# Expert products with tokens stationary and weights moving, the prompt in f32 on four column groups

## Chip, cores and metric

One core of a Trainium2 chip runs the whole program. The metric is device time in microseconds, from one launch; lower is better. The engines named are TensorE (PE, its weight loads PEld), VectorE (DVE), ScalarE (ACT), GpSimd (POOL) and SyncE (SP), which here only issues transfers.

## What is computed

One layer of a hybrid trunk for two groups of tokens, 256 prompt tokens and 1024 sample tokens of width 1024: a modulated norm, an input projection, attention and a long convolution, an output projection, and then the part that the change is in, a mixture of 16 experts with a hidden width of 2816. Each expert chooses its own tokens, 128 of the sample and 32 of the prompt:

```python
def expert_choice_ffn(x, w_router, w1, w3, w2):
    cap = EC_FACTOR * n // N_EXPERTS
    top_aff, top_idx = lax.top_k(aff.T, cap)
    xe = xf[top_idx]
    hid = jax.nn.silu(jnp.einsum('ecd,edf->ecf', xe, w1)) * jnp.einsum('ecd,edf->ecf', xe, w3)
    ye = jnp.einsum('ecf,efd->ecd', hid, w2) * top_aff[..., None].astype(xf.dtype)
    out = jnp.zeros_like(xf).at[top_idx.reshape(-1)].add(ye.reshape(-1, d))
```

The result is scaled by the modulation `g2`, added to the residual, and both streams get a final norm. All inputs and outputs are f32. The weights of the experts are 16 x 3 x 1024 x 2816 numbers, 553.6 MB, and each is read once.

## The kernel before

The program is a row of phases with a barrier between them: filters and modulation, projection, attention, convolution, output projection and routing, and `experts`. Every engine has a queue of its own that runs in the order of its code; semaphores join them. The order is written by hand.

In `experts`, the weights come in 66 chunks for each expert, 44 of w1 and w3 in turn and 22 of w2, each of 128 partitions by 1024 f32 (512 KB, eight tiles of 128x128). The class `Stream` carries them: SP loads chunk c into one of 11 raw slots once the split of chunk c-11 is done (`load`), ACT rounds it to fp32r in one of 6 slots (`split_hi`, L122) once PE has used the chunk that stood there, and DVE makes the remainder (`split_lo`, L126). ACT runs 4 chunks ahead in its code and DVE 3. `ready` is PE's wait for a chunk.

PE multiplies with the weights stationary and the tokens moving, in three terms of the split: the high part of a weight tile meets 320 columns (160 tokens high, 160 tokens low, L2856), its low part 160 columns (tokens high, L2855 and L2858). So a tile is two weight loads and two matmuls, and the low-token columns are added by ACT and DVE (L2711, L2810). SiLU is on ACT (L2706), the product and the remainder of the hidden rows on POOL (L2606, L2608). The hidden rows come out with the features on partitions, as the second product wants them. The second product gives y with features on partitions; per 128 features ACT and DVE combine and scale it (L2646 to L2648, L2743, L2745) and PE turns it back (L2848 for the sample, L2849 for the prompt). ACT applies the gates to the token rows, and POOL adds them to the residual in memory by an indexed transfer. The next expert's tokens are gathered by POOL and turned by PE (L2839) in the middle of the second product. In the last expert, rows that no later expert changes are loaded, normed and stored as ten bulk tiles (L2773) beside the products; the last rows follow at the end.

Other lines that the prediction uses, all of the stages before: L1096 is the modulation product in f32. Its eight matmuls have 2 stationary and 256 moving columns and write at partition 32q, q = 0 to 3 in turn:

```python
for k in range(KT):
    mm = pe.matmul(pa[32 * (k % 4):32 * (k % 4) + 2, 0:256], sc[:, k, :], wa[n % RA][:, k * 256:(k + 1) * 256],
                   start=(k < 4), stop=(k >= 4))
```

L1103 is an f32 product of the whole array with 2 moving columns. L1173 to L1175 are the three split terms of the filter stage, 512 moving columns in fp32r; L1182 and L1183 continue their sum with one stationary row. L1858 to L1860 are three split terms of the convolution, 512 moving columns.

## Time and profile before

| | us |
|---|---|
| runs | 3610.70, 3619.19, 3621.85 |
| median | 3619.19 |
| the profiled execution's own time | 3610.13 |
| its span, first to last instruction | 3608.1 |
| expert stage, first to last product | 1367.47 to 3588.32 |
| PE busy | 3368.8 (93%) |
| DVE busy | 2358.1 (65%) |
| ACT busy | 1923.4 (53%) |
| POOL busy | 878.8 (24%) |
| memory traffic | 790.60 MB, mean 219 GB/s |

The profile is of one execution, and its time lies at the low end of the runs shown. A matmul's record shows its whole way through the array, so neighbours overlap: what a matmul costs in a dense stretch is the distance between starts. An f32 operand and an fp32r operand both read "f32" in the shapes.

### The profile page before, as it was taken

What the parts mean: (1) busy time and instruction counts of PE and PEld (TensorE: products, weight loads), DVE (VectorE), ACT (ScalarE), POOL (GpSimd) and SP (SyncE); (2) the same over time, 40 slices, a digit from 0 to 9 for tenths busy, and PEclk for the clock granted to TensorE, in tenths of its full rate; (3) what the DMA queues carried; (4) which work ended last, traced back from release to release, by engine and by line L of the source; (5) the groups of instructions that cost most, each with busy time, mean ns of one, the idle gap of its engine ahead of it and who ended that gap; (6) DMA issues with size and microseconds to landing.
All of it is one profiled execution on the core that took longest, in us unless ns stands there. A gap on an engine that the chain in (4) does not pass through costs nothing.

```text
span 3608.1 us, 59368 instructions
## 1 busy us (share of the span) xinstructions
PE 3368.8 (93%) x23359; PEld 3137.9 (87%) x23359; DVE 2358.1 (65%) x3142; ACT 1923.4 (53%) x3184; POOL 878.8 (24%) x1124
## 2 busy tenths in 40 slices
PE   4867999899898958999999999999999999999997
PEld 2545888788787848999999999999999999999997
DVE  6764233177665466677777777777777777777776
ACT  2223222166212226666666676676676666666675
POOL 1330100011441223232132132232232232232231
PEclk8978999999999979999999999999999999999998
DMA  3545332243865237888888788788878888888785
GB/s 137 198 157 208 112 110 92 91 132 120 290 234 191 92 134 237 261 268 260 257 265 261 257 264 260 259 260 264 262 258 263 263 256 263 264 257 259 258 308 184
DMA packets 223953, 790.60 MB, mean 219 GB/s; under 512 B 28365, under 2 KB 32857, under 8 KB 219452
## 3 DMA queue, kind: packets, MB, share of 16 engines
q1 hardware_dynamic: 205356, 721.17, 60.5%
q0 software_dynamic: 18320, 65.65, 6.5%
q8 instruction: 185, 3.03, 0.3%
q14 instruction: 92, 0.75, 0.1%
HBM read 729.46 MB, written 57.26 MB: 218 GB/s over the span
## 4 chain that ended last, share of the span: by engine, by line
PE 60%; DVE 2%; ACT 0%; issue 0%; POOL 0%; DMA 0%; ACTq 0%; POOLq 0%; DVEq 0%
PE exp_ps L2856 27%; PE exp_py L2856 14%; PE exp_ps L2858 10%; PE exp_py L2858 5%; PE exp_ps L2855 2%; PE exp_ps L2839 1%; DVE exp_lo L126 0%; PE exp_py L2855 0%; PE exp_pr L2848 0%; PE exp_pp L2849 0%; DVE g_pick L2429 0%; DVE g_pick L2428 0%; DVE g_pick L2431 0%; DMA exp_xp<-hidden_rows,exp_next_q 0%; DVE exp_xb L2773 0%
## 5 line engine op out<-in xcount | busy, mean ns | idle before, releaser
L2856 PE MATMUL exp_ps<-exp_xt,exp_hi 128*128 128x320 f32 x5632 | 1444.0, 342 | 2.5 <-DVE exp_xt L2738 1.3
L126 DVE TENSOR_TENSOR exp_lo<-exp_raw,exp_hi 128x1024 fp32r<-128x1024 f32 x1056 | 1368.2, 1328 | 80.2 <-ACT exp_hi L122 77.3
L122 ACT ACTIVATE exp_hi<-exp_raw 128x1024 fp32r<-128x1024 f32 x1056 | 1117.5, 1059 | 429.7 <-PE exp_py L2858 231.5
L2858 PE MATMUL exp_ps<-exp_xt,exp_lo 128*128 128x160 f32 x4928 | 1163.2, 236 | 0.0
L2856 PEld LDWEIGHTS exp_ps<-exp_xt,exp_hi 128*128 128x128 f32 x5632 | 1009.2, 189 | 3.9 <-DVE exp_xt L2738 1.7
L2858 PEld LDWEIGHTS exp_ps<-exp_xt,exp_lo 128*128 128x128 f32 x4928 | 940.4, 191 | 0.0
L2856 PE MATMUL exp_py<-exp_hid,exp_hi 128*128 128x320 f32 x2816 | 757.5, 350 | 0.0
L2858 PE MATMUL exp_py<-exp_hid,exp_lo 128*128 128x160 f32 x2688 | 634.2, 236 | 0.0
L2606 POOL TENSOR_TENSOR exp_hd<-exp_sl,exp_s 128x160 f32<-128x160 f32 x352 | 284.7, 809 | 1021.8 <-ACT exp_sl L2706 1021.7
L2856 PEld LDWEIGHTS exp_py<-exp_hid,exp_hi 128*128 128x128 f32 x2816 | 528.7, 188 | 1.2
L2858 PEld LDWEIGHTS exp_py<-exp_hid,exp_lo 128*128 128x128 f32 x2688 | 513.8, 191 | 0.0
L2810 DVE TENSOR_TENSOR exp_s<-exp_ps,exp_cpy 128x320 f32<-128x320 f32 x352 | 172.7, 491 | 386.5 <-ACT exp_cpy L2711 386.5
L2608 POOL TENSOR_TENSOR exp_hid<-exp_hd,exp_hid 128x160 fp32r<-128x160 f32 x352 | 203.0, 577 | 352.5 <-ACT exp_hid L2702 352.5
L2711 ACT ACTIVATE exp_cpy<-exp_ps 128x320 f32<-128x320 f32 x352 | 153.6, 436 | 212.4 <-PE exp_ps L2856 210.9
L2855 PE MATMUL exp_ps<-exp_xt,exp_lo 128*128 128x160 f32 x704 | 193.2, 274 | 0.0
L503 PE MATMUL proj_bank<-proj_hh,proj_hi 128*128 128x512 f32 (+1 forms) x480 | 170.8, 356 | 2.0 <-DVE proj_lo L126 2.0
L504 PE MATMUL proj_bank<-proj_hl,proj_hi 128*128 128x512 f32 (+1 forms) x480 | 170.6, 355 | 0.0
L505 PE MATMUL proj_bank<-proj_hh,proj_lo 128*128 128x512 f32 (+1 forms) x480 | 170.2, 355 | 0.0
L362 ACT ACTIVATE proj_xr<-proj_bank 128x256 f32<-128x256 f32 (+1 forms) x44 | 19.9, 462 | 225.4 <-PE proj_bank L505 225.4
L2743 DVE SCALAR_TENSOR_TENSOR exp_ye<-exp_py,g_mod,exp_cy 128x128 f32<-128x128 f32 x128 | 44.8, 350 | 141.4 <-ACT exp_cy L2648 141.2
L2855 PEld LDWEIGHTS exp_ps<-exp_xt,exp_lo 128*128 128x128 f32 x704 | 131.8, 187 | 0.0
L2702 ACT ACTIVATE exp_hid<-exp_hd 128x160 fp32r<-128x160 f32 x352 | 113.1, 321 | 31.5 <-POOL exp_hd L2606 31.5
(430 smaller groups left out, 4490.1 us busy)
## 6 DMA issues: line engine op xcount, KB each, us to landing
exp_raw<-in_w SPq DMA_DIRECT2D x1056, 512.0 KB, 4.6
hy_table<-in_basis_s POOLq DMA_DIRECT2D x64, 512.0 KB, 5.5
carry_tiles<-in_w_ada SPq DMA_DIRECT2D x24, 1024.0 KB, 5.5
proj_raw<-in_w_in SPq DMA_DIRECT2D x24, 512.0 KB
filt_raw<-in_kbasis_s SPq DMA_DIRECT2D x18, 512.0 KB
spectrum_s<-filt_spec SPq DMA_DIRECT2D x34, 256.0 KB, 2.1
carry_flex<-spectrum_s SPq DMA_DIRECT2D x16, 512.0 KB, 3.8
features<-proj_xr SPq DMA_DIRECT2D x12, 512.0 KB, 3.0
```

The source lines that it names most:

```text
L122: act.activation(self.hi[:, c % self.ns, :], self.raw[:, c % self.nr, :], ACT.Copy).then_inc(self.hi_done, 1)
L126: dve.tensor_tensor(self.lo[:, c % self.ns, :], self.raw[:, c % self.nr, :], self.hi[:, c % self.ns, :].bitcast(F32), ALU.subtract).then_i ...
L503: pe.matmul(out, whi, hh[:, k, c0:c0 + w], start=(k == 0), stop=False)
L504: pe.matmul(out, whi, hl[:, k, c0:c0 + w], start=False, stop=False)
L505: mm = pe.matmul(out, wlo, hh[:, k, c0:c0 + w], start=False, stop=(k == KT - 1))
L2606: pool.tensor_tensor(hd[:, b], sl[:, b], s13[:, b, 1], ALU.mult).then_inc(s_hd, 1)
L2608: pool.tensor_tensor(hid[:, j, CAP:2 * CAP], hd[:, b], hid[:, j, 0:CAP].bitcast(F32), ALU.subtract).then_inc(s_hid, 1)
L2711: act.activation(cpy[:, j % 2], ps[:, 2 * (j % 2):2 * (j % 2) + 2, CAP:2 * CAP], ACT.Copy).then_inc(s_cp, 1)
L2810: dve.tensor_tensor(s13[:, j % 2], ps[:, 2 * (j % 2):2 * (j % 2) + 2, 0:CAP], cpy[:, j % 2], ALU.add).then_inc(s_add, 1)
L2855: pe.matmul(out[:, 0:CAP], wl, rhs[:, 0:CAP], start=False, stop=False)
L2856: mm = pe.matmul(out[:, 0:2 * CAP], wh, rhs, start=first, stop=last)
L2858: mm = pe.matmul(out[:, 0:CAP], wl, rhs[:, 0:CAP], start=False, stop=False)
```

## The change

The operands of the expert products change places. The tokens (128 of the sample) are stationary and the weights move, 512 columns at a time. A chunk of w1 and w3 now holds one k-tile with 512 columns of each (the last 256 hidden columns are a unit of four narrower chunks), a chunk of w2 holds one k-tile with all 1024 columns. For the sample there are three matmuls for each half of a chunk: token high by weight high, token high by weight low, token low by weight high. For the prompt's 32 tokens the raw f32 weights move, 256 columns at a time, in four f32 matmuls that write to the partitions 32q of one bank. Both are done in each chunk, and so a raw slot is free only when PE has used the chunk.

```diff
-            def product(out, c, t, rhs, first, last):
-                wh, wl = st.tile(st.hi, c, t), st.tile(st.lo, c, t)
-                if last:
-                    pe.matmul(out[:, 0:CAP], wl, rhs[:, 0:CAP], start=False, stop=False)
-                mm = pe.matmul(out[:, 0:2 * CAP], wh, rhs, start=first, stop=last)
-                if not last:
-                    mm = pe.matmul(out[:, 0:CAP], wl, rhs[:, 0:CAP], start=False, stop=False)
-                return mm
+            def samples(e, i, c):
+                w, nk, x = UNITS[i][2], KT if i < NB else FT, xt if i < NB else hid
+                for k, base in steps(i, c):
+                    xh, xl = x[:, k, 0:CAP_S], x[:, k, CAP_S:2 * CAP_S]
+                    for s in range(2):
+                        out, cols = banks(e * NU + i)[s][:, 0:w], slice(base + s * w, base + s * w + w)
+                        wh, wl = st.hi[:, c % st.ns, cols], st.lo[:, c % st.ns, cols]
+                        pe.matmul(out, xh, wh, start=(k == 0), stop=False)
+                        pe.matmul(out, xh, wl, start=False, stop=False)
+                        pe.matmul(out, xl, wh, start=False, stop=(k == nk - 1))
+            def prompts(e, i, c):
+                w, nk, x = UNITS[i][2] // 2, KT if i < NB else FT, xtp if i < NB else hidp
+                for k, base in steps(i, c):
+                    for q in range(NQ):
+                        mm = pe.matmul(banks(e * NU + i)[2][q * CAP_P:(q + 1) * CAP_P, 0:w], x[:, k, :],
+                                       st.raw[:, c % st.nr, base + q * w:base + q * w + w], start=(k == 0), stop=(k == nk - 1))
+                mm.then_inc(st.used, 1)
...
+                    for c in range(c0, c1, 2):
+                        for x in (c, c + 1):
+                            st.ready(pe, e * NC, x)
...
+                            samples(e, i, x)
+                            prompts(e, i, x)
+                        if c + 1 in TURN:
+                            hid_transposes(e, TURN[c + 1])
+                        if c + 1 == X_TURN and e < LAST:
+                            x_transposes(e + 1)
...
+        def load(sp, e, c, src):
+            if e * NC + c >= st.nr:
+                sp.wait_ge(st.used, e * NC + c - st.nr + 1 + st.ns)
```

The work is cut into seven units per expert (`UNITS`): five of 8 chunks and one of 4 for the first product, one of 22 for the second, on two sets of three banks in turn. After a unit of the first product ACT takes the SiLU out of the banks (`silu`), DVE multiplies (`gated`), and, since the hidden rows now come out with tokens on partitions, PE turns them (`hid_transposes`), ACT rounds them (`hid_hi`) and DVE makes the remainder (`hid_lo`):

```diff
+            def hid_transposes(e, b):
...
+                for i in range(nf):
+                    pe.transpose(turn_s[:, i * 128:(i + 1) * 128], hd[:, i * 128:(i + 1) * 128], g["ident"][:])
+                for i in range(nf // 2):
+                    tr = pe.transpose(turn_p[:, i * 64:(i + 1) * 64], hdp[64:128, i * 128:(i + 1) * 128], g["ident"][64:128, 64:128])
```

The second product's y has tokens on partitions, so the transposes of y and the combining of its parts are gone; DVE multiplies it by gate and modulation row in three instructions (`y_part`). POOL keeps only the indexed transfers. The prompt's rows are gathered and scattered as quarters of rows, 128 of them.

PE's queue in a chunk of the first product. Before, near the end of an expert's first chunk; `exp_ps` is the bank, `exp_xt` the tokens, `exp_hi` and `exp_lo` the weights' parts, the last figures partitions and moving columns:

```order
L2856 MATMUL exp_ps<-exp_xt,exp_hi 128x320
L2858 MATMUL exp_ps<-exp_xt,exp_lo 128x160
L2855 MATMUL exp_ps<-exp_xt,exp_lo 128x160
L2856 MATMUL exp_ps<-exp_xt,exp_hi 128x320 x2
L2858 MATMUL exp_ps<-exp_xt,exp_lo 128x160
```

After, one whole chunk and the start of the next; `exp_bank0` and `exp_bank1` are the two halves, `exp_bank2` the prompt, `exp_raw` the f32 weights, `exp_xtp` the prompt's tokens:

```order
L2843 MATMUL exp_bank0<-exp_hi,exp_xt 128x512
L2844 MATMUL exp_bank0<-exp_lo,exp_xt 128x512
L2845 MATMUL exp_bank0<-exp_hi,exp_xt 128x512
L2843 MATMUL exp_bank1<-exp_hi,exp_xt 128x512
L2844 MATMUL exp_bank1<-exp_lo,exp_xt 128x512
L2845 MATMUL exp_bank1<-exp_hi,exp_xt 128x512
L2852 MATMUL exp_bank2<-exp_raw,exp_xtp 32x256 x4
L2843 MATMUL exp_bank0<-exp_hi,exp_xt 128x512
```

Where 16 matmuls of the whole array stood in a chunk, six stand now and four of 32 output partitions, and the next chunk begins with the whole array again.

PE's queue at the transposes. Before, between two groups of 128 features of the second product (`exp_ye` is the scaled y):

```order
L2855 MATMUL exp_py1<-exp_hid,exp_lo 128x160
L2856 MATMUL exp_py1<-exp_hid,exp_hi 128x320
L2848 MATMUL exp_pr<-g_ident,exp_ye 128x128
L2849 MATMUL exp_pp<-g_ident,exp_ye 32x128
L2856 MATMUL exp_py0<-exp_hid,exp_hi 128x320
```

After, in the middle of the second unit, where the hidden rows of the first are turned (`exp_hd` those of the sample, `exp_hdp` of the prompt):

```order
L2845 MATMUL exp_bank4<-exp_hi,exp_xt 128x512
L2852 MATMUL exp_bank5<-exp_raw,exp_xtp 32x256 x4
L2825 MATMUL exp_bank6<-g_ident,exp_hd 128x128 x4
L2827 MATMUL exp_bank7<-g_ident,exp_hdp 128x64 x2
L2843 MATMUL exp_bank3<-exp_hi,exp_xt 128x512
```

The transposes of y, sixteen per expert, are gone from the second product, and those of the hidden rows, 22 and 11 per expert, stand in the first, behind the prompt's matmuls.

## Rows read from the trace of the kernel before

**Rows 1.** The page: span, busy time by engine, PE and its clock in slices.
```profile
span 3608.1 us, 59368 instructions
...
PE 3368.8 (93%) x23359; PEld 3137.9 (87%) x23359; DVE 2358.1 (65%) x3142; ACT 1923.4 (53%) x3184; POOL 878.8 (24%) x1124
...
PE   4867999899898958999999999999999999999997
...
PEclk8978999999999979999999999999999999999998
```

**Rows 2.** Window table: length, then busy us per engine, granted clock, DMA share, GB/s.
```profile
1610.29:1748.67 138.39, 138.39 (x1084) 138.28 (x1083) 99.44 (x107) 93.99 (x156) 37.36 (x56) 1.00 0.82 261
...
1367.47:3588.32 2220.85, 2217.51 (x17300) 2214.99 (x17300) 1599.62 (x1730) 1510.36 (x2497) 598.84 (x888) 1.00 0.81 261
```

**Rows 3.** Timeline of PE in an expert: start us, us, engine, line.
```profile
1700.05 0.35 PE L2856 MATMUL exp_ps<-exp_xt,exp_hi 128*128 128x320 f32 x1
1700.24 0.23 PE L2858 MATMUL exp_ps<-exp_xt,exp_lo 128*128 128x160 f32 x1
1700.31 0.35 PE L2856 MATMUL exp_ps<-exp_xt,exp_hi 128*128 128x320 f32 x1
```

**Rows 4.** Groups by line and form from 1300 us: busy us, mean ns | idle before.
```profile
L126 DVE TENSOR_TENSOR exp_lo<-exp_raw,exp_hi 128x1024 fp32r<-128x1024 f32 x1056 | 1368.2, 1328 | 80.2 <-ACT exp_hi L122 77.3
...
L122 ACT ACTIVATE exp_hi<-exp_raw 128x1024 fp32r<-128x1024 f32 x1056 | 1117.5, 1059 | 429.7 <-PE exp_py L2858 231.5 <-PE exp_ps L2856 174.0 <-PE exp_py L2856 15.5
...
L2738 DVE TENSOR_TENSOR exp_xt<-exp_ps,exp_xt 128x512 fp32r<-128x512 f32 x32 | 20.7, 686 | 19.8 <-ACT exp_xt L2641 19.0 <-issue 0.8
```

**Rows 5.** Window table, PE alone, in the convolution's 512-column products.
```profile
1004.68:1026.00 21.32, 21.32 (x96) 1.00 0.24 85
```

**Rows 6.** PE's timeline around the modulation product, and its source view (ns).
```profile
133.02 0.39 PE L1175 MATMUL filt_pk<-filt_opnd_h,filt_lo 128*128 128x512 f32 x1
133.25 0.50 PE L1103 MATMUL filt_pa<-filt_sel,g_pick 128*128 128x2 f32 x4
133.68 1.04 PE L1096 MATMUL filt_pa<-carry_tiles,filt_sc 128*2 128x256 f32 x16
134.65 0.50 PE L1173 MATMUL filt_pk<-filt_opnd_h,filt_hi 128*128 128x512 f32 x1
134.99 0.40 PE L1174 MATMUL filt_pk<-filt_opnd_l,filt_hi 128*128 128x512 f32 x1
135.23 0.40 PE L1175 MATMUL filt_pk<-filt_opnd_h,filt_lo 128*128 128x512 f32 x1
...
L1096 PE MATMUL filt_pa<-carry_tiles,filt_sc x256: 377/379/380, 133.7 to 289.2; 128*2 128x256 f32 x128
```

**Rows 7.** PE's timeline where a one-row shape follows the whole array.
```profile
102.54 0.39 PE L1175 MATMUL filt_pk<-filt_opnd_h,filt_lo 128*128 128x512 f32 x1
102.86 0.49 PE L1182 MATMUL filt_pk<-filt_mid_h,filt_sgn 1*128 1x512 f32 x1
103.19 0.38 PE L1183 MATMUL filt_pk<-filt_mid_l,filt_sgn 1*128 1x512 f32 x1
```

**Rows 8.** Weight loads by source: count, duration min/median/max ns, first and last start us.
```profile
L1096 PEld LDWEIGHTS filt_pa<-carry_tiles,filt_sc x256: 80/84/86, 133.7 to 288.9; 128*2 128x2 f32 x128
...
L2849 PEld LDWEIGHTS exp_pp<-g_ident,exp_ye x128: 94/96/98, 1471.2 to 3589.6; 128*32 128x32 f32 x128
```

**Rows 9.** PE's timeline at two transposes of y.
```profile
1622.10 0.27 PE L2848 MATMUL exp_pr<-g_ident,exp_ye 128*128 128x128 f32 x1
1622.21 0.27 PE L2849 MATMUL exp_pp<-g_ident,exp_ye 128*32 128x128 f32 x1
```

**Rows 10.** The raw chunks' tile view: time from issue to landing, us.
```profile
DMA to landing us min/median/max: 3.3/4.6/11.6
```

**Rows 11.** PE's waits in the last expert: us in total, times, longest.
```profile
PE exp_py L2855 <- POOL exp_hid L2608: 2.1, 1, 2.1
```

**Rows 12.** The chain that ended last, from the last product: start us, us.
```profile
3588.13 0.20 PE exp_py L2856
...
3594.47 1.30 DVE exp_xg L2826
```

More of the change, by code:

```diff
@@ L2491, in experts @@
+        comb = ph.sb("comb", [128, 128])
         xb = ph.sb("xb", [128, NBULK, D])
[L2492 removed]
         bss, brr, br2, broot = (ph.sb(n, [128, NTT]) for n in ("bss", "brr", "br2", "broot"))
[L2494 removed]
+        lss, lsq = ph.sb("lss", [128, 2]), ph.sb("lsq", [128, 1])
         lrr, lr2, lroot = (ph.sb(n, [128, 2]) for n in ("lrr", "lr2", "lroot"))
[L2496 to L2497 removed]
@@ L2498, in experts @@
-        ps = ph.ps("ps", [128, 4, 512])
-        py = [ph.ps(f"py{b}", [128, 512]) for b in range(2)]
-        pr = ph.ps("pr", [128, 512])
-        pp = ph.ps("pp", [CAP_P, 512])
-        choice = Choice(nc, ph, g, ps[0:NE, 2, :], py[0], py[1][0:CAP_P, :])
+        step, one = ph.sb("step", [1, 2 * NE + 2]), g["ident"][0:1, 0:1]
+        bank = [ph.ps(f"bank{b}", [128, 512]) for b in range(8)]
+        turn_s, turn_p = bank[6], bank[7]
+        choice = Choice(nc, ph, g, bank[3][0:NE, :], bank[4])
@@ L2531, in group_done, with quarters, banks @@
-        def group_done(eng, e, d):
-            if d in shared:
-                eng.wait_ge(st.used, e * NC + end[d] + 1 + st.ns)
-            else:
-                eng.wait_ge(s_g, e * len(alone) + alone.index(d) + 1)
-        def each_expert(one_expert):
-            for e in range(NE):
-                one_expert(e, e == 0)
+        def quarters(rows):
+            return rows.rearrange("t (q f) -> (t q) f", q=NQ)
+        def banks(u):
+            return bank[3 * (u % 2):3 * (u % 2) + 3]
@@ new lines, in evicted, with done, x_parts @@
+        def evicted(eng, u):
+            e, i = divmod(u, NU)
+            if i < NB:
+                eng.wait_ge(s_hd, e * NB + i + 1)
+            else:
+                eng.wait_ge(s_row, e + 1)
+        def done(eng, e, i):
+            eng.wait_ge(st.used, e * NC + UNITS[i][1] + st.ns)
+        def x_parts(n):
+            for b, bank_b in enumerate(banks(n * NU)[0:2]):
+                yield (lambda c0: xt[:, 4 * b:4 * b + 4, c0:c0 + CAP_S]), bank_b[:].rearrange("p (k t) -> p k t", k=4)
@@ new lines, in scatter @@
+                pool.tensor_tensor(step[:, NE + e:NE + e + 1], one, one, ALU.mult)
+                pool.indirect_dma_start(g["X"], rows_of("rows_s", e), ys[:], None, compute_op=ALU.add).then_inc(s_sc, 16)
+                pool.indirect_dma_start(quarters(g["X"]), rows_of("rows_q", e), yq[:], None, compute_op=ALU.add).then_inc(s_sc, 16)
+            pool.wait_ge(s_ix, 1)
+            gather(0)
+            for e in range(NE):
+                if e < LAST:
+                    pool.wait_ge(s_xtr, e * 3 + 3)
+                    gather(e + 1)
+                if e:
+                    scatter(e - 1)
@@ L2625, in _ @@
+            pool.wait_ge(s_xtr, NE * 3)
+            pool.wait_ge(s_sc, LAST * 32)
+            pool.tensor_tensor(step[:, 2 * NE:2 * NE + 1], one, one, ALU.mult)
+            pool.indirect_dma_start(xg[:], None, g["X"], rows_of("rows_s", LAST)).then_inc(s_xr, 16)
+            pool.indirect_dma_start(xq[:], None, quarters(g["X"]), rows_of("rows_q", LAST)).then_inc(s_xr, 16)
             for s in s_bst:
@@ new lines, in y_part, with rows_out @@
+            def y_part(e, x):
+                b3 = banks(e * NU + NB)
+                if x < 2:
+                    cols = slice(x * WB, x * WB + WB)
+                    return dve.scalar_tensor_tensor(ys[:, cols], b3[x][:], g["gate_s"][:, e:e + 1], row_s[:, cols], ALU.mult, ALU.mult)
+                return dve.scalar_tensor_tensor(yq[:], b3[2][:, 0:DQ], g["gate_q"][:, e:e + 1], row_q[:], ALU.mult, ALU.mult)
+            def rows_out(e):
+                done(dve, e, NB)
+                if e:
+                    dve.wait_ge(s_sc, e * 32)
+                else:
+                    dve.wait_ge(s_const, 16 * (1 + NQ))
+                    dve.wait_ge(choice.s_tab, 2)
+                for x in range(3):
+                    ins = y_part(e, x)
+                ins.then_inc(s_row, 1)
@@ L2787, in _ @@
             x_lo(0)
-            def one_expert(e, first):
+            for e in range(NE):
                 for c in range(NC):
@@ new lines, in steps @@
+            def steps(i, c):
+                c0, _, w = UNITS[i]
+                for r in range(WB // w):
+                    yield (c - c0) * (WB // w) + r, r * 2 * w
+            def samples(e, i, c):
[8 more added lines that the diff above has]
+                        pe.matmul(out, xl, wh, start=False, stop=(k == nk - 1))
@@ L2900, in arrange @@
+            pe.wait_ge(s_lss, 1)
+            pe.matmul(turn_p[:, 0:1], comb[:], lsq[:], start=True, stop=True).then_inc(s_lq, 1)
 def arrange(i):
```

457 lines of the change are left out of this document (183 added, 274 removed).

## The prediction

> **What bounds the kernel now.** I read the page first: TensorE is busy 93% of the span, at 9 tenths in every slice from the sixteenth to the next to last, and its clock row stands at 9 there too [rows 1]. Then the window table, expert by expert. The expert stage runs from 1367.47 to 3588.32 us, 2220.85 us of the 3608.1, and one expert takes 138.39 us, in which PE is busy for all 138.39 at a granted clock of 1.00 (2.4 GHz), DVE for 99.4, ACT for 94.0, and DMA moves 261 GB/s [rows 2]. So in this stage the end is set by PE's queue alone, and what another engine is spared or given costs nothing as long as it keeps up. The change touches nothing ahead of this stage. The timeline shows what PE's time consists of: from one 320-column matmul to the next is 0.26 us (1700.05 to 1700.31), 0.19 for it and 0.07 for the 160-column one behind it [rows 3]. Eight such pairs are one chunk of weights: 2.06 us, 66 chunks 136 us, and the transposes are the rest of the 138.39.
>
> **Samples: 16 matmuls a chunk become 6 wide ones.** Each k-tile now has two halves of three 512-column matmuls (one k-tile a chunk). The row that is nearest is the 512-column stretch of the convolution, also in split terms with the same stationary operand in two neighbours: 95 matmuls start between 1004.68 and 1026.00 (the 96th counted began before), so 94 steps in 21.32 us, 0.227 each [rows 5]. Six in steady state: 1.36 us. At 0.235, the step in the filter stage (134.99 to 135.23 is 0.24) [rows 6], it would be 0.05 more.
>
> **Prompt: four f32 matmuls on four column groups.** The trace has this very shape in the modulation step L1096: f32, 256 moving columns, output at partition 32q, 8 matmuls a step. The row says x16 for 8 matmuls, so an f32 matmul is two records (256 for 128 program matmuls in the source view) [rows 6]. Sixteen records begin at 133.68 and end at 134.72; a record lasts 0.379, so the last begins near 134.34. The sixteen are four rounds on the four groups, and 0.66 us for three steps is 0.22 a round (0.215 after the stagger inside a round). One after another they would need 16 of these. So the four groups do run side by side, and a chunk's four matmuls are two rounds, 0.43 us. Taken alone that is the gain of the change: 1.36 + 0.43 = 1.79 us against 2.06.
>
> At this place the Trainium skill, "TensorE: Matmul & The Clock Gate", section "Measured speedup vs the span model", gives a measured 3.07 times for four matmuls packed by rows (2.38 for three by columns) and not four. By it the prompt part would be 4 x 0.43 / 3.07 = 0.56 us, and the whole estimate 0.13 x 1056 = 137 us higher. The row here shows all but the full four, so the sum goes by the row; the page's result stands beside rival 2.
>
> **What is added between the two shapes.** After the last record of L1096, at 134.34, the next full-array matmul starts at 134.65, 0.31 later where a record's streaming is 0.215; and the second full one starts 0.34 behind the first where the step is 0.23 [rows 6]. So leaving the column groups costs 0.10 + 0.11 = 0.21 us. The same stands where the filter stage goes from full matmuls to one-row ones: 102.54 to 102.86 is 0.32, and the next step 0.33 [rows 7]. Entering costs the same first part: 0.32 in place of 0.227. All other switches of dtype or shape on the whole array (133.02 to 133.25 to L1103) have no such gap [rows 6]. After the change every chunk goes in and out once, 1056 times.
>
> From the first sample matmul of a chunk to that of the next: 0.34 (first to second) + 4 x 0.227 + 0.32 (sixth to the first prompt one) + prompt to next sample. The last is 0.97 for 8 matmuls (133.68 to 134.65) less two rounds of 0.215 = 0.54. The weights of the prompt part have 32 columns and not 2; a load of 32 is 96 ns against 84 [rows 8], and I add 0.02. Sum 2.13 us against 2.06. Bounds: below, the 0.11 after the exit not paid (if the second load slips beside the first stream), 2.02; above, four loads of 32 columns one after another, as long as one of 128, which by the 0.11 of the exit is 0.09 more, and the step 0.235, together 2.27. I take 2.13, since both switch costs repeat to 0.01 in all places looked at.
>
> **Per expert.** 62 chunks x 2.13 = 132.1. The narrow unit's four chunks have 12 matmuls of half the width and two k-tiles of prompt, the same columns with more starts: 2.2 each, 8.9. Transposes: 10 of x and 22 of the hidden rows, 0.11 each (1622.10 to 1622.21) [rows 9], 3.5; those replace 16 of y and 10 of x. Eleven prompt transposes read 64 partitions, six times between full ones. A one-row shape switched [rows 7], so I add six times 0.45 = 2.7 (at least six times 0.1, at most six times 0.6). Sum **147.2 us**, 8.8 above 138.39.
>
> **What lies beside it.** DVE: 66 splits at 1.33, plus per expert 12 products, 6 hidden and 2 x remainders and 3 output parts at up to 0.69 each, 104 us of 147. ACT: 66 x 1.06 + 27 copies and SiLUs at up to 0.69, 89 us [rows 4]. POOL gives up its two operations for each pair of chunks and only gathers and scatters; PE gains nothing from that. The product of a unit is wanted by PE's transposes three chunks (6 us) after the unit ends, and ACT and DVE need about 3 us for it; behind `gated` on DVE are queued splits that have a lead of three chunks. The raw slots are freed later: load c waits until PE has used chunk c-11, no longer until its split was made. ACT wants it when PE has finished c-6, five chunks or 10.6 us later; landing takes 4.6 us in the middle and 11.6 at most [rows 10], and five more chunks stand between ACT's need and PE's. I cost it at nothing; without this cover it would be a few us at single places. Bytes are the same, at a lower rate.
>
> **Ends.** 16 x 147.2 = 2355. The last expert has no x transposes (-1). Before it had 6.6 us more than the others (2220.85 - 16 x 138.39 = 6.6 [rows 2]), 2.1 of them in a wait of PE for POOL's remainder [rows 11], since DVE also scales the bulk rows; with slower chunks I leave 2. Stage 2356, +135. The tail from the last matmul to the scaled rows was 3588.13 to 3594.47 [rows 12]; now three parts and three sums instead of gate, transposes and two sums: +1. The profiled execution took 3610.13 (span 3608.1), so 3746; the median shown is 3619.19, 9 higher, so **3755 us**, +3.8%.
>
> **Rivals.** (1) *Faster.* The switch costs nothing where the array is kept full, because it was read in a stage with other waits. Place: each of 1056 round trips; price -0.34 us each, -359 us, so 3396; DVE with 104 us and the DMA (34.6 MB in 125 us, 277 GB/s against 261 at a share of 0.82 [rows 2]) would still follow. It decides from the point at which a chunk takes less than (138.8 - 15.1) / 62 = 1.995 us, that is when less than 0.20 of the 0.34 is paid. Against it: the warm switches show the same gap wherever they stand, with nobody waited for. The Trainium skill, "TensorE: Matmul & The Clock Gate", section "Architectural detail: the array is 16× 32×32, not 1× 128×128", says a sub-array can multiply while others still load; by that rule the exit would be free. The Trainium skill, "TensorEngine Tiling (Array Packing)", section "Key Properties", says that changing the mode drains the engine; the trace agrees, with the 0.10.
> (2) *Costlier groups.* 32-column weights in four groups load one after another and show: +0.09 a chunk, 3850, and with steps of 0.235 3893. For it: no row has 32 columns in all groups. Against it: within a round of 0.215 they would be hidden.
> (3) *Cheap exit.* The second load is hidden: -0.11 x 1056, 3639.
> (4) *The change doesn't do what it says:* groups run in turn, +1.29 a chunk, 5117. L1096 speaks against it.
> (5) *Late weights:* PE waits once in each lap of 11 slots for some 2 us: 96 laps, 3947.
>
> **How the numbers follow.** Forecast (3700 to 3800) 0.60, (3) 0.10, (2) 0.10, (1) 0.12, a switch so cheap that nothing changes 0.03, (5) 0.03, (4) 0.02. The range holds the forecast, (2) and (3): 3630 to 3893. About 0.3% is what a measurement of this kernel can tell from no change: faster 0.12, same 0.03, slower 0.85.
>
> **What would show it.** Right: an expert period of 146 to 149 us with PE busy throughout; six sample matmuls at 0.34, then 0.227; two rounds of prompt records 0.215 apart; 0.32 in and 0.31 out. Wrong: a prompt-to-sample step near 0.23 (rival 1), rounds longer than 0.215 (rival 2), or PE waiting for a split or for DMA (rival 5). The price of the 64-partition transposes is the least founded term; it moves the sum by at most 33 us.

## The result, and the profile after

| | before | after |
|---|---|---|
| runs | 4 | 4 |
| median, us | 3620.52 | 3773.61 |
| lowest to highest | 3610.70 to 3628.77 | 3770.50 to 3783.19 |
| the profiled execution | 3610.13 | 3770.50 |
| its span | 3608.1 | 3768.7 |
| one expert | 138.39 | 148.95 |
| expert stage, first to last product | 2220.85 | 2385.16 |

The changed kernel takes 1.0433 times as long (95% interval 1.0408 to 1.0459): slower by 4.3%. The forecast was 3755 us, so its sign and size hold; it is 19 us short.

The page of the kernel after, span, busy time by engine, and PE and its granted clock in 40 slices, to be set beside [rows 1]:

```profile
span 3768.7 us, 54507 instructions
...
PE 3530.0 (94%) x22416; PEld 2305.0 (61%) x22416; DVE 2249.7 (60%) x2849; ACT 1697.3 (45%) x2194; POOL 389.7 (10%) x326
...
PE   4877999798998859999999999999999999999997
...
PEclk8988999899998879999999999999999999999999
```

PE is still at 9 tenths throughout the expert stage and its clock at 9. It has fewer instructions than before (22416 for 23359), and is busy for longer.

The window table of the kernel after, one expert and then the whole stage (length, then busy us of PE, PEld, DVE, ACT and POOL with their instructions, granted clock, DMA share, GB/s), which answers to [rows 2]:

```profile
1487.17:1636.12 148.95, 148.95 (x1028) 86.65 (x1024) 92.90 (x90) 79.78 (x93) 6.41 (x6) 1.00 0.75 247
1363.87:3749.03 2385.16, 2383.69 (x16358) 1386.08 (x16358) 1491.09 (x1440) 1284.74 (x1507) 112.37 (x92) 1.00 0.75 244
```

PE is busy for all of an expert's 148.95 us at the full clock, DVE for 93, ACT for 80, and the transfers run at 0.75. Every engine but PE was given time back (POOL most: 37.36 us per expert fell to 6.41), and the end did not move with any of them. All PE's waits in the stage, in us in total, number of times and longest, are two:

```profile
PE exp_bank L2843 <- DVE exp_lo L126: 1.4, 1, 1.4
PE exp_bank L2843 <- DVE exp_xt L2693: 1.0, 1, 1.0
```

So the change is slower with nothing late. PE is filled by its own steps, and they have to be read one by one. PE's timeline over one chunk, where L2843 to L2845 are the three sample terms and L2852 the prompt (eight records for four f32 matmuls):

```profile
2000.33 0.64 PE L2852 MATMUL exp_bank<-exp_raw,exp_xtp 128*32 128x256 f32 x8
2000.90 0.50 PE L2843 MATMUL exp_bank<-exp_hi,exp_xt 128*128 128x512 f32 x1
2001.24 0.39 PE L2844 MATMUL exp_bank<-exp_lo,exp_xt 128*128 128x512 f32 x1
2001.47 0.40 PE L2845 MATMUL exp_bank<-exp_hi,exp_xt 128*128 128x512 f32 x1
2001.71 0.39 PE L2843 MATMUL exp_bank<-exp_hi,exp_xt 128*128 128x512 f32 x1
2001.94 0.40 PE L2844 MATMUL exp_bank<-exp_lo,exp_xt 128*128 128x512 f32 x1
2002.17 0.40 PE L2845 MATMUL exp_bank<-exp_hi,exp_xt 128*128 128x512 f32 x1
2002.50 0.64 PE L2852 MATMUL exp_bank<-exp_raw,exp_xtp 128*32 128x256 f32 x8
```

2000.33 to 2002.50 is one chunk, 2.17 us. The distances between starts are 0.57 (prompt to first sample matmul), 0.34, four of 0.23 to 0.24, and 0.33 (last sample matmul to prompt). A record of eight matmuls that ends at 0.64, with 0.379 for one record, holds two rounds on the four groups: the last record begins 0.26 behind the first. Inside a round the four begin over 0.02, so the second round begins 0.24 behind the first.

The tail is as long as before. The chain's rows at the last product and the scaled rows, which answer to [rows 12]:

```profile
3748.46 0.61 PE exp_bank L2852 x8
...
3755.92 1.30 DVE exp_xg L2798
```

From the last product, 3749.03, to the span's end is 19.7 us; before it was 3608.1 less 3588.32, 19.8.

### The profile page after: what moved, and what is told of

It is laid out like the page before. It is cut to its first block, busy times and chain, and to the rows that moved or that the text cites. A ratio compares the mean times of both kernels' runs of the same rounds, so it can differ in the third digit from the quotient of the medians.

```text
span 3768.7 us, 54507 instructions
## 1 busy us (share of the span) xinstructions
PE 3530.0 (94%) x22416; PEld 2305.0 (61%) x22416; DVE 2249.7 (60%) x2849; ACT 1697.3 (45%) x2194; POOL 389.7 (10%) x326
## 4 chain that ended last, share of the span: by engine, by line
PE 63%; DVE 1%; DMA 0%; ACT 0%; POOL 0%; issue 0%; SPq 0%; POOLq 0%; ACTq 0%; DVEq 0%
PE exp_bank L2843 18%; PE exp_bank L2852 16%; PE exp_bank L2844 13%; PE exp_bank L2845 13%; PE exp_bank L2825 1%; PE exp_bank L2827 1%; PE exp_bank L2811 0%; DMA out_y<-exp_xb 0%; DVE g_pick L2424 0%; DVE g_pick L2423 0%; DVE g_pick L2426 0%; DMA exp_xb<-residual 0%; DMA exp_xq<-hidden_rows,g_rows_q 0%; PE exp_bank L2815 0%; DVE exp_lo L126 0%
## 5 line engine op out<-in xcount | busy, mean ns | idle before, releaser
L126 DVE TENSOR_TENSOR exp_lo<-exp_raw,exp_hi 128x1024 fp32r<-128x1024 f32 x1056 | 1284.2, 1224 | 607.8 <-ACT exp_hi L122 605.2
L2843 PE MATMUL exp_bank<-exp_hi,exp_xt 128*128 128x512 f32 (+1 forms) x1536 | 652.2, 425 | 1.0 <-DVE exp_xt L2693 1.0
L2844 PE MATMUL exp_bank<-exp_lo,exp_xt 128*128 128x512 f32 (+1 forms) x1536 | 579.9, 378 | 0.0
L2845 PE MATMUL exp_bank<-exp_hi,exp_xt 128*128 128x512 f32 (+1 forms) x1536 | 577.2, 376 | 0.0
L2843 PEld LDWEIGHTS exp_bank<-exp_hi,exp_xt 128*128 128x128 f32 x1536 | 287.7, 187 | 288.9 <-issue 224.4
L2852 PE MATMUL exp_bank<-exp_raw,exp_xtp 128*32 128x256 f32 (+1 forms) x6144 | 450.6, 373 | 0.0
L2845 PEld LDWEIGHTS exp_bank<-exp_hi,exp_xt 128*128 128x128 f32 x1536 | 289.2, 188 | 58.2
L2843 PE MATMUL exp_bank<-exp_hi,exp_hid 128*128 128x512 f32 x704 | 314.8, 447 | 1.5 <-DVE exp_lo L126 1.4
L2844 PEld LDWEIGHTS exp_bank<-exp_lo,exp_xt 128*128 128x128 f32 x1536 | 289.6, 189 | 30.5
L2844 PE MATMUL exp_bank<-exp_lo,exp_hid 128*128 128x512 f32 x704 | 279.3, 397 | 0.0
L2845 PE MATMUL exp_bank<-exp_hi,exp_hid 128*128 128x512 f32 x704 | 277.7, 394 | 0.0
L2852 PEld LDWEIGHTS exp_bank<-exp_raw,exp_xtp 128*32 128x32 f32 x6144 | 124.8, 108 | 241.5 <-issue 233.0
L2852 PE MATMUL exp_bank<-exp_raw,exp_hidp 128*32 128x256 f32 x2816 | 224.9, 391 | 0.0
L2843 PEld LDWEIGHTS exp_bank<-exp_hi,exp_hid 128*128 128x128 f32 x704 | 131.7, 187 | 145.8 <-issue 124.4
L2845 PEld LDWEIGHTS exp_bank<-exp_hi,exp_hid 128*128 128x128 f32 x704 | 132.2, 188 | 32.0
L2844 PEld LDWEIGHTS exp_bank<-exp_lo,exp_hid 128*128 128x128 f32 x704 | 132.5, 188 | 16.7
```

Source lines behind the costliest of these rows:

```text
L126: dve.tensor_tensor(self.lo[:, c % self.ns, :], self.raw[:, c % self.nr, :], self.hi[:, c % self.ns, :].bitcast(F32), ALU.subtract).then_i ...
L2843: pe.matmul(out, xh, wh, start=(k == 0), stop=False)
L2844: pe.matmul(out, xh, wl, start=False, stop=False)
L2845: pe.matmul(out, xl, wh, start=False, stop=(k == nk - 1))
L2852: mm = pe.matmul(banks(e * NU + i)[2][q * CAP_P:(q + 1) * CAP_P, 0:w], x[:, k, :], st.raw[:, c % st.nr, base + q * w:base + q * w + w], st ...
```

## Experiments

Times of the kernel before, taken on the same chips as these: 3612.82 us (median of 11 runs) beside the first four, 3614.28 (7 runs) beside the others. "Period" is the time of one expert of the middle of the stage, first x transpose to first x transpose. A kernel with a ratio and no number of runs was run twice; the two with one run have no ratio.

### Half as many switches

The samples of two chunks first, then the prompts of both. The same instructions, 33 round trips per expert in place of 66.

```diff
                         for x in (c, c + 1):
                             st.ready(pe, e * NC, x)
...
                             samples(e, i, x)
+                        for x in (c, c + 1):
                             prompts(e, i, x)
```

> Sample matmuls of two chunks, then the prompt matmuls of the same two: same matmuls, half the round trips between the whole array and the column groups (33 per expert, 528 fewer in all). Theory of the switch: a round trip costs 0.105 (second matmul after the exit) + 0.087 (entry) + 0.129 (exit) = 0.32 us in the changed kernel's trace, so 169 us less: a span near 3600 us, a period of 138.4 us per expert, about the time of the kernel before. Rival theory, the gaps belong to the alternation of f32 and fp32r operands within a chunk or to a slow issue of small matmuls: the same share of the gaps stays with the matmuls and the time stays near 3770.

Measured: 3597.02 us (8 runs), 0.9964 of the kernel before (0.9947 to 0.9981); the period is 137.36. PE's timeline of this kernel:

```profile
2003.40 0.39 PE L2845 MATMUL exp_bank<-exp_hi,exp_hid 128*128 128x512 f32 x1
2003.71 1.07 PE L2852 MATMUL exp_bank<-exp_raw,exp_hidp 128*32 128x256 f32 x16
2004.71 0.50 PE L2843 MATMUL exp_bank<-exp_hi,exp_hid 128*128 128x512 f32 x1
2005.06 0.40 PE L2844 MATMUL exp_bank<-exp_lo,exp_hid 128*128 128x512 f32 x1
```

The period fell by 11.59 us for 33 round trips, 0.351 each. Two chunks' prompts take 1.00 us from first to next sample matmul (2003.71 to 2004.71), where one chunk's took 0.57: the second costs 0.43, two rounds, and no switch. That is the whole loss of the change and a little more: with the prompts moved behind both chunks' samples it is 0.4% faster than the kernel before. The small matmuls are as many as in the changed kernel, so their number isn't what costs.

### The same columns without column groups

One f32 matmul of the whole array with 256 moving columns stands in place of the four of a chunk: the same two passes of 256 columns, no column group. It leaves out the prompt's product.

```diff
-                    for q in range(NQ):
-                        mm = pe.matmul(banks(e * NU + i)[2][q * CAP_P:(q + 1) * CAP_P, 0:w], x[:, k, :],
-                                       st.raw[:, c % st.nr, base + q * w:base + q * w + w], start=(k == 0), stop=(k == nk - 1))
+                    mm = pe.matmul(banks(e * NU + i)[2][:, 0:w], g["ident"][:],
+                                   st.raw[:, c % st.nr, base:base + w], start=(k == 0), stop=(k == nk - 1))
```

> The four prompt matmuls of a k-tile are replaced by one f32 matmul of the whole array with as many moving columns (256) and another stationary tile; it leaves out the prompt's expert product. It streams two passes of 0.215, as long as the two rounds did, and alternates f32 and fp32r as before, but never leaves the whole array. Theory of the switch: the gaps of 0.32 us vanish 1056 times, span near 3430 us, steps of 0.235 after the f32 matmul. Rival (alternation of operand types, or PE waiting for weights): the gaps stay and so does 3770.

Measured: 3429.66 us, 0.9492 of the kernel before (0.9462 to 0.9523); the period is 126.29. PE's timeline:

```profile
2000.66 0.39 PE L2845 MATMUL exp_bank<-exp_hi,exp_hid 128*128 128x512 f32 x1
2000.89 0.59 PE L2851 MATMUL exp_bank<-exp_raw,g_ident 128*128 128x256 f32 x2
2001.13 0.58 PE L2843 MATMUL exp_bank<-exp_hi,exp_hid 128*128 128x512 f32 x1
2001.55 0.39 PE L2844 MATMUL exp_bank<-exp_lo,exp_hid 128*128 128x512 f32 x1
...
2002.25 0.39 PE L2844 MATMUL exp_bank<-exp_lo,exp_hid 128*128 128x512 f32 x1
```

The sixth sample matmul is followed after 0.23, not 0.33. From the f32 matmul to the second sample matmul is 0.66: 0.43 for two f32 passes and 0.227 for one sample step, with nothing between. A switch of dtype and of moving width has no gap; a switch of the column groups has. The three steps after that are 0.233 each (2001.55 to 2002.25), not 0.227: slower steps follow the f32 matmul here too, with no column group left. Over the stage the four steps of a chunk behind the second matmul lose about 0.015 against 0.227, where those of the changed kernel lose twice that. The period is 22.66 us below that of the changed kernel, 66 chunks, 0.343 each. The f32 passes do stay visible: they are the 0.43 that the prediction put down for them.

### Groups of four chunks

Samples of four chunks, then their prompts. The split slots are now freed after the samples and the raw slots after the prompts, on a semaphore of its own, and the turn of x moves to the nearest group's end.

```diff
-    X_TURN = 53
+    X_TURN = 51
...
+        s_raw = ph.sem("raw_used")
...
-            eng.wait_ge(st.used, e * NC + UNITS[i][1] + st.ns)
+            eng.wait_ge(s_raw, e * NC + UNITS[i][1])
...
-                sp.wait_ge(st.used, e * NC + c - st.nr + 1 + st.ns)
+                sp.wait_ge(s_raw, e * NC + c - st.nr + 1)
...
-                        pe.matmul(out, xl, wh, start=False, stop=(k == nk - 1))
+                        mm = pe.matmul(out, xl, wh, start=False, stop=(k == nk - 1))
+                mm.then_inc(st.used, 1)
...
-                mm.then_inc(st.used, 1)
+                mm.then_inc(s_raw, 1)
...
-                    for c in range(c0, c1, 2):
-                        for x in (c, c + 1):
+                    for c in range(c0, c1, 4):
+                        cl = min(c + 4, c1) - 1
+                        for x in range(c, cl + 1):
...
+                        for x in range(c, cl + 1):
                             prompts(e, i, x)
```

> Sample matmuls of four chunks, then the prompt's four; a semaphore of its own frees the rounded slots after the sample part, and the raw slots after the prompt part. 17 round trips per expert in place of 66, 784 fewer. Theory of the switch: 251 us less, span near 3518 us, period 133.3 us, faster than the kernel before by 2 to 3%. Rival: a raw slot is now held up to four chunks longer, so loads start later (5 us ahead of ACT's need where landing takes 4.1 in the middle); if that decides, ACT and DVE wait for DMA, PE for DVE, and the period stays above 136 us.

Measured: 3491.10 us (4 runs), 0.9663 of the kernel before (0.9636 to 0.9691); the period is 130.61, 49 round trips fewer than in the changed kernel, 0.374 each. PE's timeline:

```profile
2005.08 0.39 PE L2846 MATMUL exp_bank<-exp_hi,exp_hid 128*128 128x512 f32 x1
2005.40 1.93 PE L2854 MATMUL exp_bank<-exp_raw,exp_hidp 128*32 128x256 f32 x32
2007.26 0.50 PE L2844 MATMUL exp_bank<-exp_hi,exp_hid 128*128 128x512 f32 x1
2007.60 0.40 PE L2845 MATMUL exp_bank<-exp_lo,exp_hid 128*128 128x512 f32 x1
...
2008.53 0.39 PE L2846 MATMUL exp_bank<-exp_hi,exp_hid 128*128 128x512 f32 x1
2008.75 0.39 PE L2844 MATMUL exp_bank<-exp_hi,exp_hid 128*128 128x512 f32 x1
...
2009.89 0.39 PE L2846 MATMUL exp_bank<-exp_hi,exp_hid 128*128 128x512 f32 x1
```

Here the sample steps can be followed farther from the switch. Over the stage the median step is 0.336, 0.235, 0.230, 0.232, 0.231 and then 0.227 up to the next switch; in the rows, 2007.60 to 2008.53 is four steps of 0.233, and 2008.53 to 2009.89 six of 0.227. In the changed kernel (six sample matmuls between switches) no step is ever far enough from one to have 0.227. That is why it came out below what was expected: with each round trip some slower steps go too.

In the last expert this order isn't free. The longest wait of PE in this kernel's stage stands there:

```profile
PE exp_bank L2844 <- DVE exp_lo L126: 7.7, 1, 7.7
```

Another of 3.1 us, for the hidden rows, stands beside it; the changed kernel has 1.4 us in its last expert.

### One column group for all four

The prompt's matmuls of all k-tiles but the first and last of a unit write to group 0, one after the other. It leaves out most of the prompt's sum.

```diff
-                        mm = pe.matmul(banks(e * NU + i)[2][q * CAP_P:(q + 1) * CAP_P, 0:w], x[:, k, :],
+                        p = 0 if 0 < k < nk - 1 else q
+                        mm = pe.matmul(banks(e * NU + i)[2][p * CAP_P:(p + 1) * CAP_P, 0:w], x[:, k, :],
```

> In all k-tiles but the first and the last of a unit the four prompt matmuls write to the same column group; it leaves most of the prompt's sum wrong. Theory that four groups run side by side: in one group the eight passes run in turn, 1.72 us in place of 0.44, in 52 of 66 k-tiles' chunks and more of the narrow unit's: between 1000 and 1250 us more, span 4770 to 5020. Rival, that the rounds are a matter of how records are written and the four never overlapped: unchanged, near 3770.

Measured: 4841.07 us (one run), period 216.16. PE's timeline:

```profile
2003.06 1.91 PE L2853 MATMUL exp_bank<-exp_raw,exp_hidp 128*32 128x256 f32 x8
2004.90 0.50 PE L2843 MATMUL exp_bank<-exp_hi,exp_hid 128*128 128x512 f32 x1
```

The same eight records take 1.91 us in place of 0.64, and 1.84 to the next sample matmul in place of 0.57. Taking 0.13 off both for the way out, eight passes in one group are 1.71 us and in four groups 0.44: 3.9 times faster, so the four groups run side by side. The Trainium skill, "TensorE: Matmul & The Clock Gate", section "Measured speedup vs the span model", has 3.07 times for four matmuls packed by rows; for these four f32 matmuls by columns the measurement is 3.9, and it decides. Entry (0.33, 2002.73 to 2003.06) and exit cost what they cost with four groups.

### Groups of eight, and what the late release of the raw slots costs

The third experiment's kernel with groups of eight chunks: nine round trips per expert instead of seventeen.

```diff
-                    for c in range(c0, c1, 4):
-                        cl = min(c + 4, c1) - 1
+                    for c in range(c0, c1, 8):
+                        cl = min(c + 8, c1) - 1
...
-    TURN = {11: 0, 19: 1, 27: 2, 35: 3, 43: 4, 47: 5}
+    TURN = {15: 0, 23: 1, 31: 2, 39: 3, 43: 4, 51: 5}
...
-    X_TURN = 51
+    X_TURN = 59
```

> As the fours, with up to eight chunks in a group: 9 round trips per expert in place of 17. The switch alone would give 128 x 0.36 = 46 us less than the fours (span near 3445 us). But eight of the eleven raw slots are now held until the prompt part, so only three chunks are loaded ahead of a group; a load takes 4.6 to 5.7 us in the middle and the rest of the group has to arrive at the pace of the DMA (about 1.9 us a chunk) while the sample part takes 1.36 us a chunk. Theory that supply takes over: PE waits 1 to 2 us for a split in each group, the gain is gone, span 3500 to 3650 us. Rival (the switch still decides): 3445 us.

Measured: 3567.06 us, 0.9861 of the kernel before (0.9828 to 0.9893): 2% slower than groups of four, although there are fewer switches. The periods are no longer equal, 131.4 to 136.5. The window table of 1500 to 3000 us, then the longest waits of ACT, of PE's weight loads and of PE in it, and the time from issue to landing of a raw chunk:

```profile
1500.00:3000.00 1500.00, 1449.90 (x11431) 1074.44 (x11424) 1004.68 (x995) 869.00 (x1035) 93.73 (x69) 1.00 0.73 269
...
ACT exp_hi L122 <- DMA exp_raw<-in_w: 617.5, 440, 8.5
...
PEld exp_bank L2844 <- DVE exp_lo L126: 77.6, 70, 3.1
...
PE exp_bank L2844 <- DVE exp_lo L126: 49.5, 51, 2.7
...
DMA to landing us min/median/max: 3.4/7.6/12.8
```

ACT, which in the changed kernel waits for PE and in this stretch never for a transfer, waits 617 of 1500 us for raw chunks; DVE's split is late behind it, and PE waits. The prompts of eight chunks hold eight of the eleven raw slots until the group's end, and then the loads come in a burst: a chunk takes 7.6 us to land where it took 4.1 in the changed kernel and 5.7 in groups of four. The transfers have time left (share 0.73), so the slots are what is missing; that is read from these rows, and no run with more slots was made. Of 1, 2, 4 and 8 chunks in a group, 4 is the best.

### Groups of four, and whole transposes for the prompt's hidden rows

Kernel of the third experiment; the product of the prompt stands on partitions 64 to 127, and partitions 0 to 63 are cleared once, so the transposes can be of the full array. ACT takes the upper half of each.

```diff
-                    turn_p[:, 0:nf * CAP_P].rearrange("p (i l t) -> p i l t", i=nf // 2, l=2))
+                    turn_p[:, 0:nf * 64].rearrange("p (i h l t) -> p i h l t", i=nf // 2, h=2, l=2)[:, :, 1])
...
+            dve.memset(hdp[0:64, :], 0.0).then_inc(s_hz, 1)
...
+                pe.wait_ge(s_hz, 1)
...
-                    tr = pe.transpose(turn_p[:, i * 64:(i + 1) * 64], hdp[64:128, i * 128:(i + 1) * 128], g["ident"][64:128, 64:128])
+                    tr = pe.transpose(turn_p[:, i * 128:(i + 1) * 128], hdp[:, i * 128:(i + 1) * 128], g["ident"][:])
```

> The fours with one more edit: the prompt's hidden rows are turned by transposes of all 128 partitions (the lower 64 zero) and not of 64, so that this step no longer leaves the whole array. Theory: the 64-partition form costs the entry (0.204 in place of 0.109) and a second exit (0.153 in place of 0.11, then 0.105 at the next matmul) six times per expert, 0.24 us each, 23 us in all: span near 3468 us against 3491. Rival (transposes don't switch): unchanged.

Measured: 3473.04 us (4 runs), 0.9602 of the kernel before (0.9579 to 0.9624). The period is 129.21, 1.40 below that of the third experiment: 0.23 for each of six turns. The turn in the timeline of the changed kernel first, then in this one:

```profile
1689.16 0.65 PE L2825 MATMUL exp_bank<-g_ident,exp_hd 128*128 128x128 f32 x4
1689.75 0.33 PE L2827 MATMUL exp_bank<-g_ident,exp_hdp 64*128 64x64 f32 x2
1690.01 0.50 PE L2843 MATMUL exp_bank<-exp_hi,exp_xt 128*128 128x512 f32 x1
```

```profile
1522.79 0.66 PE L2829 MATMUL exp_bank<-g_ident,exp_hd 128*128 128x128 f32 x4
1523.28 0.38 PE L2831 MATMUL exp_bank<-g_ident,exp_hdp 128*128 128x128 f32 x2
1523.41 0.47 PE L2847 MATMUL exp_bank<-exp_hi,exp_xt 128*128 128x512 f32 x1
```

0.85 us with 64-partition transposes, 0.62 with whole ones. A matmul of 64 partitions is a switch as well: turned whole, the prompt's rows have more columns to move and still take less time. Of the kernels that compute everything this is the fastest, 4.0% below the one before and 8% below the changed one.

### Six raw slots in place of eleven

The changed kernel with the ring of raw slots cut, to price the late release that the prediction put at nothing.

```diff
-        st = Stream(ph, 11, 6, ph.sem("chunk_used"), 1)
+        st = Stream(ph, 6, 6, ph.sem("chunk_used"), 1)
```

> The changed kernel with 6 raw slots in place of 11. Asks how much cover the transfers have. A load of chunk c then starts when PE has used c-6, just when ACT may split it, and landing takes 4.1 us in the middle; split high and low take 2.3 us more, and PE wants the chunk 10.8 us later. Theory that the step of the sum that costed the later release at nothing had much room: ACT waits for DMA in each chunk, PE hardly ever, and the time stays within 20 us of 3770. Rival (late weights): PE waits for DVE's splits each time a landing is above 8 us, the time grows by over 40 us.

Measured: 3812.55 us, 1.0540 of the kernel before (1.0508 to 1.0571), 39 us above the changed kernel. Of the fourteen periods of the middle twelve are 148.95, to the hundredth that of the changed kernel, one is 148.99 and one 149.65. Between the two profiled executions lie 40.5 us: 4.5 of a later start of the stage, which varies by itself, 0.7 in these periods, and 35 in the last expert. ACT's longest wait in 1500 to 3000 us, then, from 3500 us on, the longest of PE and ACT:

```profile
ACT exp_hi L122 <- DMA exp_raw<-in_w: 666.3, 616, 5.8
...
PE exp_bank L2843 <- DVE exp_lo L126: 27.6, 5, 12.6
...
ACT exp_ys L2645 <- DMA exp_xb<-residual: 48.4, 9, 12.1
```

In the middle of the stage ACT now waits for transfers 666 of 1500 us and PE only once, for 0.7: the chunks of lead between ACT and PE cover it. In the last expert SP's queue also carries the loads of the bulk tiles. SP's timeline there (start, length of the row, source and tile; the row's length contains its waits):

```profile
3661.35 0.43 SPq L2549 DMA_DIRECT2D exp_xb<-residual  x1
3663.15 2.49 SPq L2540 DMA_DIRECT2D exp_raw<-in_w  x2
3665.68 0.45 SPq L2549 DMA_DIRECT2D exp_xb<-residual  x1
3675.96 3.66 SPq L2540 DMA_DIRECT2D exp_raw<-in_w  x2
```

A bulk load stands behind weight loads that wait for PE to free a slot; ACT's square of the bulk tile waits for that load, with the next splits queued behind it on ACT, and PE waits for the splits. This order of causes is read from the rows; no run moved the bulk loads. So the late release is free in the changed kernel for two separate reasons: lead enough in every expert, and eleven slots in the last.

### What stands behind PE

Almost all of the prompt's product left out, to see what bounds the stage once PE is fast.

```diff
                 for k, base in steps(i, c):
+                    if k:
+                        continue
                     for q in range(NQ):
...
-                                       st.raw[:, c % st.nr, base + q * w:base + q * w + w], start=(k == 0), stop=(k == nk - 1))
+                                       st.raw[:, c % st.nr, base + q * w:base + q * w + w], start=True, stop=True)
```

> The changed kernel with the prompt's matmuls left out in all k-tiles but the first of each unit; it leaves out most of the prompt's products. 59 chunks per expert lose 0.569 (prompt to next sample) + 0.087 (entry) + 0.105 (second load) + 0.05 (slower steps) = 0.81 us. By PE alone a period of 101 us and a span near 3005 us. Theory: PE is no longer the bound then, the 34.6 MB per expert are; at 310 to 330 GB/s they take 105 to 112 us, span 3070 to 3180 us, with ACT waiting for DMA. Rival (DVE, 93 us busy in a period, decides by its order): like PE alone, near 3005.

Measured: 3036.99 us (one run), period 101.94. The window table of 1500 to 3000 us:

```profile
1500.00:3000.00 1500.00, 1484.66 (x7552) 1174.27 (x7551) 1328.37 (x1311) 1168.38 (x1376) 107.46 (x84) 1.00 0.97 352
```

PE is still busy for 99% of it, and the period is near the 101 expected for PE alone. The transfers follow at 352 GB/s with a share of 0.97, so the expectation that they would hold the stage at 310 to 330 GB/s falls. They are near their end here, though: an expert's 34.6 MB at 352 GB/s are 98 us, so a period much under that isn't to be had at this rate.

## Why the prediction held, and where it was off

**What bounds the kernel.** PE alone, as predicted: 148.95 of 148.95 us busy, waits of 2.4 us in the whole stage, DVE at 93 (at most 104 was said) and ACT at 80 (89).

**Sample steps, 0.227 each: too small.** This is the term that was mis-sized. The four steps behind the second are 0.235, 0.235, 0.231 and 0.234, not 0.227. The 0.227 came from a stretch of 94 uninterrupted steps [rows 5]; the nearer row was the 0.235 two steps behind a switch [rows 6], which the prediction named as a bound ("0.05 more") and didn't take. The third experiment shows both values in one kernel, the slow one first after each switch. It is 0.027 us a chunk, 28 us over 1056 chunks, and the miss in the stage is 29; the smaller terms below nearly cancel.

**Prompt, two rounds, 0.43.** Held but for 0.025: the two rounds begin 0.24 apart and not 0.215. The prediction named longer rounds as the sign of rival 2 and had put 0.02 a chunk down for it. The second experiment's two passes in one matmul take the same 0.43, the first experiment's second prompt adds 0.43, and the groups run 3.9 times faster than in turn. Taken alone, the change's gain is what was said: without the switches a chunk's steps in the second experiment (0.23, 0.24, 0.42 and four of 0.227 to 0.233) sum to 1.81 us, where 1.79 was worked out.

**Switches.** In: 0.322 (0.32 predicted). Prompt to next sample matmul: 0.569 (0.56). Second matmul: 0.340 (0.34). The price of a round trip in the sum was 0.34; by differences of whole kernels it is 0.343 (no groups), 0.351 (pairs) and 0.374 (fours). All three hold some slower steps, the last two more of them. That the cause is the switch is shown: the second experiment takes out the f32 and the width as causes, the first the number of small matmuls.

The Trainium skill, "TensorEngine Tiling (Array Packing)", section "Key Properties", says that a change of the tiling mode drains the engine. The traces agree, with 0.09 us on the way in, 0.13 on the way out and 0.11 for the weight load that no longer hides.

**32-column weight loads.** Predicted 96 ns from [rows 8], +0.02 a chunk. The source view of L2852 on PEld (count, minimum, median and maximum in ns):

```profile
L2852 PEld LDWEIGHTS exp_bank<-exp_raw,exp_xtp x6144: 106/109/153, 1366.7 to 3698.0; 128*32 128x32 f32 x199
```

109 ns, and almost hidden: the second round comes 0.025 later than that of the 2-column weights, where 0.02 was put down, and the step from the prompt to the next sample matmul came out 0.009 above the sum's 0.56. It is paid once behind each entry: the four rounds of a pair of chunks, in the first experiment, take 0.43 more for two more rounds. That the wider load makes it isn't isolated. The part of rival 2 with loads one after another, 0.09 a chunk, fell; its other part, steps of 0.235, was right.

**Per expert.** 62 chunks at 2.167 are 134.4 (132.1 predicted), the narrow unit 8.8 (8.9), the transposes and their turns 5.9 (3.5 + 2.7 = 6.2): 149.0 against 147.2. The least founded term, the 64-partition transposes, held in kind: a turn of 4 and 2 is 0.85, of which the sixth experiment takes 0.23 away. The six turns take 4.81 us (five of 0.849, one of 0.569); less 22 transposes at 0.11 that leaves 0.40 for each turn's prompt transposes and their switch, where 0.45 was put down.

**Covers.** DVE, ACT, the raw slots and POOL at nothing: held. Raw chunks landed in 4.1 us and at most 10.7. The kernel with six slots shows how much cover there was.

**Ends.** The last expert has 2 us more than the others (2385.16 - 16 x 148.95 = 2.0), as predicted. The tail got nothing added (+1 predicted). The stage began at 1363.87, 3.6 us earlier; in the kernels of the experiments, which share every instruction before it, it began anywhere from 1357.5 to 1376.9, so that is no effect of the change. The sum for the profiled execution: 3746 + 29 (stage 2385 for 2356) - 1 (tail) - 3.6 (start) = 3770, measured 3770.5. So the forecast missed this execution by 24.5 us; that it misses the median by 19 is luck, since the 9 us that it added from the profiled execution to the median were 3 this time.

**Rivals.** (1), free switches, is wrong in the kernel and right in what it priced: with the switches gone in the second experiment the time is 3429.66, where 3396 was worked out (13 us of that are a later start of the stage, and slower steps stayed). (3), a hidden second load, fell: 0.34 in every chunk. (4), groups in turn, fell; made so in the fourth experiment it costs 1067 us, 1.01 a chunk and not 1.29. The 1.29 (6 passes more at 0.215) holds for each k-tile that ran in turn: 50 of full width and 6 of half in an expert give 68.4 us, and the period grew by 67.2. The others, the first and last of each unit, still ran side by side. (5), late weights, fell: no wait.

**Left open.** Why steps behind short matmuls take 0.23 to 0.24. In pairs of chunks, ten steps behind each switch average 0.233, in groups of four only four do. It isn't the switch alone: they follow the f32 matmul of the second experiment, and in the sixth, behind the transposes of the whole array, the steps stay between 0.224 and 0.236 up to the tenth. In the profile PE's weight loads wait there for "issue"; no run tells a queue that is short of instructions apart from something in the array. A prompt in split terms on the column groups wasn't tried, nor were groups of six chunks.

## What to carry to other kernels

Count the switches of the array's shape as you count matmuls: here each round trip between the whole array and column groups costs 0.35 us, more than a 512-column matmul (one to 64 partitions, behind the column groups, 0.23), and it shows only as PE time, never as a wait. Packing pays when the packed work is batched; with the same instructions in another order, 66 round trips per expert are a loss of 4.3% and 17 a gain of 3.4%. The batch is bounded by the buffers that it holds: the slots of one group must leave enough for the loads to run ahead.

## What the runs showed of the chip that was not expected

- Behind the short f32 matmuls the price goes on: 0.23 to 0.24 in place of 0.227 for at least four 512-column matmuls, 0.03 us for each chunk of the changed kernel and about half of that where no column group is used.
- Transposes with 64 input partitions between whole ones cost 0.23 us a turn; clearing the other 64 partitions once and turning all 128 is free otherwise.
- An f32 matmul between fp32r ones on the whole array, with other widths, costs its two passes and, beside the slower steps behind it, nothing else.
- DVE's split of a chunk took 1328 ns on average in the kernel before [rows 4], and 1224 in the kernel after and 1220 to 1224 in all eight experiments, with POOL almost idle. The group row of the page of after, then two rows of the kernel before's timeline:

```profile
L126 DVE TENSOR_TENSOR exp_lo<-exp_raw,exp_hi 128x1024 fp32r<-128x1024 f32 x1056 | 1284.2, 1224 | 607.8 <-ACT exp_hi L122 605.2
```

```profile
2091.90 0.85 POOL L2606 TENSOR_TENSOR exp_hd<-exp_sl,exp_s 128x160 f32<-128x160 f32 x1 [0.68 <-ACT exp_sl L2706]
...
2092.28 1.55 DVE L126 TENSOR_TENSOR exp_lo<-exp_raw,exp_hi 128x1024 fp32r<-128x1024 f32 x1
```

  The trace of the kernel before separates the cases. 367 splits begin, like this one, while POOL is at its product (L2606) or remainder (L2608) of the hidden rows, and 349 of them take about 1.55 us. 319 splits are already running when POOL's operation begins, and 370 meet neither; none of these 689 takes more than 1.23. So a split is late by 0.33 us when POOL was there first. No run moved POOL's work alone.
- One core moved 352 GB/s for 1500 us on end, with all engines at work, where the expert stage of the kernel before ran at 261 [rows 2]. The Trainium skill, "DMA: Bandwidth & Descriptors", section "Specifications", puts the limit of a core at about 358 GB/s; the trace is just under it, at a share of 0.97.
